# Weight splitting, head order and parameter loads rearranged in the first attention phase of a two-block transformer kernel

## The chip, the cores and the metric

The kernel runs on one core of a Trainium2 chip. The core has five engines that run their own instruction streams in order: TensorE (PE in the profile, with its weight loads as PEld), VectorE (DVE), ScalarE (ACT), GpSimd (POOL) and SyncE (SP, here used only to issue DMAs). They meet at semaphores. The metric is the device time of one execution in microseconds (us); lower is better. Three executions of the kernel before took 3204.54, 3206.93 and 3213.89 us.

## The reference, cut to what matters

A sequence of 256 tokens of width 2048 goes through two transformer blocks, all in float32. The change touches the first half of the first block:

```python
h = rms_norm(x, mix_norm_g)
q, kv, gate_logits, conv_in = jnp.split(h @ w_in, splits, axis=-1)
attn = nsa_attention(q, kv, gates, rel_bias, cmp_pos, cmp_w1, cmp_w2)   # 16 query heads, three branches
conv = conformer_conv(conv_in, conv_w, conv_b, conv_ln_g, conv_ln_b)    # GLU, 31 taps, LayerNorm, swish
x = x + jnp.concatenate([attn, conv], axis=-1) @ w_out
```

The three attention branches of a head (compressed, selected, window) are computed as one: scores, bias, softmax, a gate for each branch, and then the product with the values. `compress_tokens` uses `cmp_w1`, `cmp_w2` and `cmp_pos`, 2 MB of parameters in all as they are loaded (each twice, for both partition halves).

## The kernel before, in words

**Matrix products.** Every large weight matrix is cut into units of 128 partitions by up to 1152 words. A unit goes through four steps. SP loads it into one of four slots of `w_raw`. ACT copies it, rounded, into `w_hi` (`hi`, line 513). DVE or POOL subtracts: `w_lo = w_raw - w_hi` (`lo`, line 776, on DVE; the loop at line 761 on POOL). PE multiplies with both (`unit`, line 1318): for each 128x128 tile one matmul with `w_hi` (line 1329, 512 columns, since the activation is split the same way) and one with `w_lo` (line 1330, 256 columns). A unit of the phases of interest has 8 such pairs. The semaphore `lo_ready[s]` tells PE that a slot is split and SP that `w_raw` of the slot may be loaded again; `unit_used` tells ACT that PE has finished with `w_hi` of a slot; `chunk_out` counts the results that DVE has taken from the banks of PSUM, and `free` (line 1333) makes PE wait for it before it writes a bank again.

**Phases of the first block.** `conv` (32 units), `kv` (24), `gates` (2), `q` (16), then the 16 units of `w_out_conv` (the convolution's rows of `w_out`), woven into the loop over the 16 attention heads, then `w_out`. In the kernel before, POOL makes `w_lo` for all of these but the first three units of `conv` and the phase `w_out`, which DVE makes.

**The head loop.** Each engine has its own loop over `h`, written out by hand:

- PE: `scores(h + 1)` (lines 1478 to 1482), `turns(h - 1)` (eight transposes, line 1316), from `h = UNIT0 = 6` on `conv_unit(h - 6)`, then `values(h - 1)` (lines 1504 to 1509). So the scores are one head ahead.
- DVE: `scores(h)` adds the bias and takes maxima (lines 992 to 997); from h = 7 on `conv_out(h - 7)` adds the result of a unit to x (lines 1021, 1022); `weighted(h - 1)` scales the exponentials by gate over sum (lines 1004, 1006, 1008); in odd heads `y_lo` splits the pair's output (line 1014). Heads 0 to 5 also carry the LayerNorm of the convolution (lines 1030 to 1050).
- ACT: `exps(h)` (line 620), in odd heads `y_hi` (line 634), `turned(h - 1)` copies the transposed weights out of PSUM (lines 627 to 629), from h = 6 on `hi` of unit h - 2.

Units 0 to 10 and 13 of `w_out_conv` all use bank 0. `conv_unit(n)` therefore waits, for n up to 10, until `conv_out(n - 1)` has emptied it: `free("w_out_conv", 0, min(n, 11))`.

**The compression parameters.** SP issues twelve DMAs for them (lines 405 to 407: four times one of 512 KB, one of 8 KB and one of 16 KB) behind the first four units of `conv`. PE needs them in the phase `kv` (line 1435).

## Time and profile before

| | us |
|---|---|
| median of three runs (lowest, highest) | 3206.93 (3204.54, 3213.89) |
| profiled execution, its own time | 3204.54 |
| its span, first to last instruction | 3202.7 |
| PE busy | 2982.5 (93%) |
| DVE busy | 2122.8 (66%) |
| ACT busy | 1296.6 (40%) |
| POOL busy | 210.4 (7%) |
| mean granted clock of TensorE | 0.97 |

The profiled execution's own time is 1.8 us longer than its span, and it is the fastest of the three. A row of the timeline reads: start, duration, engine, line of the kernel, operation, tiles written and read, shapes, count; in square brackets how long the engine had been idle before, and what ended it. "SPq" is the issue of a DMA by SP.

### The profile page before, as it was taken

The numbers are of one execution on the slowest core, as the hardware profiler recorded it, in microseconds if no ns is written. First come the engines' busy times: TensorE is split into PE (matmuls) and PEld (weight loads), VectorE is DVE, ScalarE is ACT, GpSimd is POOL, SyncE is SP. The second block draws the span as 40 slices with busy tenths as digits, with TensorE's granted clock in tenths as the row PEclk, the third lists the DMA queues.
The fourth block names the chain that finished last, engine by engine and source line by source line (L and its number), as shares of the span: only waits on it lengthen the run. The fifth ranks groups of instructions, "written<-read, shape, count | busy, mean of one in ns | idle before, by whom it ended". The sixth has DMA issues, their size and how long they took to land.

```text
span 3202.7 us, 49487 instructions
## 1 busy us (share of the span) xinstructions
PE 2982.5 (93%) x16768; PEld 2556.1 (80%) x16768; DVE 2122.8 (66%) x3199; ACT 1296.6 (40%) x1613; POOL 210.4 (7%) x97
## 2 busy tenths in 40 slices
PE   7998998999999999779999889899998999999998
PEld 6886777888888888658788777777887888888887
DVE  5967756885787686657775566566756665665665
ACT  3324534443333334324443444444334443333332
POOL 4863110000000000000000000000000000000000
PEclk9998898999999999889999999999999999999999
DMA  9653144556555555334445445445554655565653
GB/s 224 178 142 96 40 98 126 184 183 190 177 175 192 180 186 159 114 97 143 143 146 184 145 138 151 139 149 158 184 184 131 195 186 185 181 192 184 188 169 122
DMA packets 595858, 507.25 MB, mean 158 GB/s; under 512 B 90027, under 2 KB 594619, under 8 KB 595131
## 3 DMA queue, kind: packets, MB, share of 16 engines
q1 hardware_dynamic: 594176, 503.61, 52.0%
q0 software_dynamic: 560, 2.12, 0.2%
q8 instruction: 49, 0.80, 0.1%
q10 hardware_dynamic: 1035, 0.40, 0.1%
q14 instruction: 38, 0.31, 0.0%
HBM read 503.88 MB, written 2.12 MB: 158 GB/s over the span
## 4 chain that ended last, share of the span: by engine, by line
PE 80%; DVE 13%; issue 3%; ACT 2%; DVEq 0%; ACTq 0%; DMA 0%
PE banks L1329 49%; PE banks L1330 25%; DVE w_lo L781 3%; DVE arena L797 2%; PE banks L1316 1%; PE banks L1372 1%; DVE hp_f L1008 1%; ACT w_hi L519 1%; DVE arena L1095 1%; PE banks L1364 1%; DVE arena L844 1%; DVE arena L1123 1%; DVE yp L1127 1%; DVE arena L1124 1%; ACT arena L670 0%
## 5 line engine op out<-in xcount | busy, mean ns | idle before, releaser
L1329 PE MATMUL banks<-hp,w_hi 128*128 128x512 f32 x5120 | 1840.2, 403 | 113.3 <-DVE w_lo L781 67.0
L519 ACT ACTIVATE w_hi<-w_raw 128x1024 fp32r<-128x1024 f32 (+2 forms) x960 | 992.1, 1045 | 1320.2 <-PE banks L1330 1142.4
L1330 PE MATMUL banks<-hp,w_lo 128*128 128x256 f32 x5120 | 1443.7, 282 | 0.0
L781 DVE TENSOR_TENSOR w_lo<-w_raw,w_hi 128x1024 fp32r<-128x1024 f32 (+2 forms) x873 | 1031.6, 1205 | 552.8 <-ACT w_hi L519 532.4
L1329 PEld LDWEIGHTS banks<-hp,w_hi 128*128 128x128 f32 x5120 | 972.1, 190 | 367.6 <-issue 70.9
L1330 PEld LDWEIGHTS banks<-hp,w_lo 128*128 128x128 f32 x5120 | 977.4, 191 | 2.4 <-issue 1.9
L1329 PE MATMUL banks<-yp,w_hi 128*128 128x512 f32 x2176 | 780.9, 403 | 6.8 <-DVE yp L1127 5.5
L1330 PE MATMUL banks<-yp,w_lo 128*128 128x256 f32 x2176 | 614.6, 282 | 0.0
L1329 PEld LDWEIGHTS banks<-yp,w_hi 128*128 128x128 f32 x2176 | 415.1, 191 | 110.3 <-DVE yp L1127 6.8
L1330 PEld LDWEIGHTS banks<-yp,w_lo 128*128 128x128 f32 x2176 | 416.6, 191 | 0.1
L797 DVE TENSOR_REDUCE arena<-banks 128x256 f32<-128x512 f32 (+1 forms) x392 | 251.5, 684 | 201.3 <-PE banks L1330 201.0
L766 POOL TENSOR_TENSOR w_lo<-w_raw,w_hi 128x1024 fp32r<-128x1024 f32 x87 | 208.2, 2395 | 220.0 <-ACT w_hi L519 219.9
L1329 PE MATMUL banks<-arena_r,w_hi 128*128 128x512 f32 x272 | 101.0, 410 | 14.7 <-DVE w_lo L781 14.3
L899 DVE SCALAR_TENSOR_TENSOR banks<-arena,vec,banks 128x256 f32<-128x256 f32 x232 | 102.0, 486 | 3.6
L670 ACT ACTIVATE arena<-arena 128x512 f32<-128x512 f32 x44 | 27.8, 633 | 158.2 <-DVE arena L1095 110.0
L1095 DVE SCALAR_TENSOR_TENSOR arena<-arena,vec 128x256 f32<-128x256 f32 x176 | 77.6, 482 | 11.7 <-DVE arena L1089 5.8
L1330 PE MATMUL banks<-arena_r,w_lo 128*128 128x256 f32 x272 | 77.6, 285 | 0.0
L1329 PEld LDWEIGHTS banks<-arena_r,w_hi 128*128 128x128 f32 x272 | 52.5, 193 | 28.5 <-issue 14.3
L1372 PE MATMUL banks<-arena,cst 128*128 128x256 f32 x192 | 49.1, 411 | 18.8 <-ACT arena L579 12.3
L1067 DVE TENSOR_TENSOR x<-banks,x 128x256 f32 (+1 forms) x128 | 53.3, 417 | 17.5 <-PE banks L1330 17.5
L1372 PEld LDWEIGHTS banks<-arena,cst 128*128 128x128 f32 x192 | 38.1, 204 | 27.5 <-ACT arena L579 14.9
L704 ACT ACTIVATE arena<-arena,small 128x128 f32<-128x128 f32 x64 | 28.6, 448 | 72.6 <-DVE small L1175 72.6
(198 smaller groups left out, 1451.3 us busy)
## 6 DMA issues: line engine op xcount, KB each, us to landing
w_raw<-in_w_in SPq DMA_DIRECT2D x480, 256.0 KB, 3.2
w_raw<-in_w_up SPq DMA_DIRECT2D x352, 256.0 KB, 3.6
w_raw<-in_w_ffn_up SPq DMA_DIRECT2D x176, 256.0 KB, 3.4
w_raw<-in_w_ffn_gate SPq DMA_DIRECT2D x176, 256.0 KB, 3.0
w_raw<-in_w_down SPq DMA_DIRECT2D x160, 256.0 KB, 3.0
w_raw<-in_w_ffn_down SPq DMA_DIRECT2D x160, 256.0 KB, 2.9
w_raw<-in_w_out SPq DMA_DIRECT2D x128, 256.0 KB, 3.2
w_raw<-in_w_mla_proj SPq DMA_DIRECT2D x64, 256.0 KB, 2.9
```

What stands on the lines that cost most here:

```text
L519: nc.scalar.activation(w_hi[:, s, 0:n], w_raw[:, s, 0:n], ACT.Copy).then_inc(hi_ready, 1)
L766: nc.gpsimd.tensor_tensor(w_lo[:, s, 0:n], w_raw[:, s, 0:n], w_hi[:, s, 0:n].bitcast(f32), ALU.subtract)\
L781: v.tensor_tensor(w_lo[:, s, 0:n], w_raw[:, s, 0:n], w_hi[:, s, 0:n].bitcast(f32), ALU.subtract)\
L797: v.tensor_reduce(dst, pair(b)[0:rows], X, ALU.add).then_inc(chunk_out, 1)
L844: ins = v.scalar_tensor_tensor(dst[:, t, :], x[:, t, :], vcol(NORM_GAIN[k], t), nv[:, 2, :], ALU.mult, ALU.mult)
L899: ins = v.scalar_tensor_tensor(conv_y[:, t, :] if k == TAPS - 1 else acc, src, w, acc, ALU.mult, ALU.add)
L1008: ins = v.tensor_scalar(e[:, lo_:hi_], e[:, lo_:hi_], c[:, j:j + 1], None, ALU.mult)
L1067: link(v.tensor_tensor(xt, banks[:, c, 0:T], xt, ALU.add))
L1095: ins = v.scalar_tensor_tensor(dst[:, c, :], buf[:, c, k:k + T], vdyn("ffn_conv_w", at_ch[c] + k * 2 * FT), dst[:, c, :], ALU.mult, ALU.add)
L1329: mm(banks[:, b, :], w_hi[:, s, at:at + P], rhs[:, kt, :], start=kt == kt_first, stop=False)
L1330: ins = mm(banks[:, b, 0:T], w_lo[:, s, at:at + P], rhs[:, kt, 0:T], start=False, stop=kt == kt_last)
L1372: ins = mm(banks[:, 4, 0:T], ones, sq[:, t, :], start=t == 0, stop=t == KT - 1)
```

## The change

Four things are rewritten; the arithmetic stays as it is.

1. The loads of `cmp_w1`, `cmp_pos` and `cmp_w2` go from SP's queue to ACT's. ACT issues them after the first normalisation, once `normed_lo` has reached 4, ahead of all of its further work.
2. At the start, POOL makes `w_lo` of all units of `conv`, the first three included. ACT splits units 2 and 3 between the pieces of the normalised activation.
3. For the 16 units of `w_out_conv`, DVE makes `w_lo` and not POOL: one in each of heads 0 to 3, and from head 7 on one in each head ahead of `conv_out`.
4. The head loop is in another order on PE, DVE and ACT, as the rows below show, and so is what follows it.

```diff
--- before.py
+++ after.py
@@ -398,13 +398,6 @@
                     unit("conv", 0, 4 * t + u, [(lambda s, h=h: w_raw[:, s, 0:4 * GC].rearrange(
                         "p (k n) -> p k n", n=GC)[:, :, h * P:(h + 1) * P],
                         rows(w_in, 4 * u, 4, ds(CONV0 + h * CCH + t * P, P))) for h in range(2)])
-                if t == 0:
-                    for half in range(2):
-                        lo, hi_ = half * HD, (half + 1) * HD
-                        for kv, w1 in enumerate((w1k, w1v)):
-                            sp.dma_start(w1[lo:hi_], A["cmp_w1"][0, kv].rearrange("(l d) j -> d l j", d=HD)).then_inc(loaded["cmp"], 16)
-                            sp.dma_start(pos_rows[0:CLEN, kv, half, :], A["cmp_pos"][0, kv]).then_inc(loaded["cmp"], 16)
-                            sp.dma_start(w2[lo:hi_, kv, :], A["cmp_w2"][0, kv]).then_inc(loaded["cmp"], 16)
             for g in range(6):
                 for u in range(4):
                     halves("kv", 0, 4 * g + u, w_in, 4 * u, 4, KV0 + g * GC)
@@ -559,12 +552,12 @@
                 if k == 3:
                     x_squares("x_normed", 2)
                 root(ROOT[k])
-                if between:
-                    between()
                 for b in range(4):
                     act.wait_ge(sem("normed"), 4 * NSPLIT[k] + b + 1)
                     nc.scalar.activation(hp[:, 4 * b:4 * b + 4, 0:T], nrm[:, 4 * b:4 * b + 4, :], ACT.Copy)\
                         .then_inc(sem("normed_hi"), 1)
+                    if between and b < 2:
+                        between(b)
 
             def root(count, nv=nv):
                 act.wait_ge(sem("variance"), count)
@@ -585,9 +578,16 @@
                     hi(ph, i, j)
 
             x_squares("x_transposed", 1)
-            his("conv", 0, 0, 3)
-            norm(0, lambda: hi("conv", 0, 3))
-
+            his("conv", 0, 0, 2)
+            norm(0, lambda b: hi("conv", 0, 2 + b))
+
+            act.wait_ge(sem("normed_lo"), 4)
+            for half in range(2):
+                lo, hi_ = half * HD, (half + 1) * HD
+                for kv, w1 in enumerate((w1k, w1v)):
+                    act.dma_start(w1[lo:hi_], A["cmp_w1"][0, kv].rearrange("(l d) j -> d l j", d=HD)).then_inc(loaded["cmp"], 16)
+                    act.dma_start(pos_rows[0:CLEN, kv, half, :], A["cmp_pos"][0, kv]).then_inc(loaded["cmp"], 16)
+                    act.dma_start(w2[lo:hi_, kv, :], A["cmp_w2"][0, kv]).then_inc(loaded["cmp"], 16)
             def glu_sigmoid(t):
 
                 act.wait_ge(chunk_out, C0["conv"] + 2 * t + 2 + LEAD)
@@ -634,14 +634,14 @@
                 nc.scalar.activation(yp[:, n, 0:T], banks[:, 1, 0:T], ACT.Copy).then_inc(sem("nsa_hi"), 1)
 
             for h in range(NQ):
+                if h >= 3 and h % 2:
+                    y_hi((h - 3) // 2)
                 exps(h)
                 if h == 0:
                     act.wait_ge(sem("conv_centred"), 1)
                     nc.scalar.activation(conv_sq, conv_y, ACT.Square).then_inc(sem("conv_squares"), 1)
                 if h == 2:
                     root(ROOT["conv"], nv_conv)
-                if h >= 3 and h % 2:
-                    y_hi((h - 3) // 2)
                 if h >= 1:
                     turned(h - 1)
                 if h == 3:
@@ -652,10 +652,9 @@
                     nc.scalar.activation(yp[:, CT:KT, 0:T], conv_y, ACT.Copy).then_inc(sem("conv_hi"), 1)
                 if h >= UNIT0:
                     hi("w_out_conv", 0, h - UNIT0 + 4)
+            his("w_out_conv", 0, 14, 16)
             turned(NQ - 1)
-            hi("w_out_conv", 0, 14)
             y_hi(NQ // 2 - 1)
-            hi("w_out_conv", 0, 15)
             first("w_out")
             stream("w_out", post=squares("w_out"))
             norm(1)
@@ -758,8 +757,8 @@
             pool.wait_ge(sem("bias_stored"), 16)
             pool.dma_start(bias_win, bass.AP(bias_d.tensor, 0, [[1, P], [3 * P, NQ], [1, T]])).then_inc(loaded["bias"], 16)
 
-            for ph in ("conv", "kv", "gates", "q", "w_out_conv"):
-                for j in range(3 if ph == "conv" else 0, UPS[ph]):
+            for ph in ("conv", "kv", "gates", "q"):
+                for j in range(UPS[ph]):
                     s = slot_of(ph, j)[0]
                     n = unit_words(ph, j)
                     pool.wait_ge(hi_ready, U0[ph] + j + 1)
@@ -871,7 +870,6 @@
             v.tensor_scalar(vcol("diff_norm_g_2", 0, 2), vcol("diff_norm_g_2", 0, 2), 1.0 - LAM0, None, ALU.mult)
             v.tensor_tensor(small[:, 8:9], vcol("lambda_q1_2"), vcol("lambda_k1_2"), ALU.mult)
             link(v.tensor_tensor(small[:, 9:10], vcol("lambda_q2_2"), vcol("lambda_k2_2"), ALU.mult))
-            lows("conv", 0, 0, 3)
             norm(0)
             dve.wait_ge(sem("normed_lo"), 4)
             link(v.memset(u[:, :, 0:32], 0.0))
@@ -1023,8 +1021,8 @@
 
             for h in range(NQ):
                 scores(h)
-                if h >= UNIT0 + 1:
-                    conv_out(h - UNIT0 - 1)
+                if h >= 3 and h % 2:
+                    y_lo((h - 3) // 2)
                 if h == 0:
                     dve.wait_ge(sem("conv_sum"), 1)
                     link(v.tensor_scalar(nv_conv[:, 0, :], banks[:, 0, 0:T], 1.0 / CCH, None, ALU.mult))
@@ -1048,14 +1046,20 @@
                 if h == 5:
                     dve.wait_ge(sem("conv_hi"), 1)
                     v.tensor_tensor(yp[:, CT:KT, T:], conv_y, yp[:, CT:KT, 0:T].bitcast(f32), ALU.subtract).then_inc(sem("mixed"), 1)
-                if h >= 3 and h % 2:
-                    y_lo((h - 3) // 2)
+                if h < 4:
+                    lo("w_out_conv", 0, h)
+                if h >= UNIT0 + 1:
+                    lo("w_out_conv", 0, h - UNIT0 + 3)
+                    conv_out(h - UNIT0 - 1)
+            lo("w_out_conv", 0, 13)
             conv_out(9)
+            lo("w_out_conv", 0, 14)
             weighted(NQ - 1)
             conv_out(10)
-            y_lo(7)
+            lo("w_out_conv", 0, 15)
             for n in range(11, 14):
                 conv_out(n)
+            y_lo(7)
             first("w_out")
             conv_out(14)
             conv_out(15)
@@ -1524,26 +1528,24 @@
             pe.wait_ge(sem("v_tok"), 2)
             pe.wait_ge(sem("cmp_kv"), 1)
             pe.wait_ge(sem("gates_tok"), 1)
-            scores(0)
-            pe.wait_ge(sem("conv_done"), 1)
-            sums(banks[:, 0, 0:T], conv_y, CT).then_inc(sem("conv_sum"), 1)
             for h in range(NQ):
-                if h < NQ - 1:
-                    scores(h + 1)
+                scores(h)
+                if h == 0:
+                    pe.wait_ge(sem("conv_done"), 1)
+                    sums(banks[:, 0, 0:T], conv_y, CT).then_inc(sem("conv_sum"), 1)
+                if h >= UNIT0:
+                    conv_unit(h - UNIT0)
                 if h >= 1:
                     turns(h - 1)
+                    values(h - 1)
                 if h == 1:
                     pe.wait_ge(sem("conv_squares"), 1)
                     sums(banks[:, 0, T:], conv_sq, CT).then_inc(sem("conv_sum"), 1)
-                if h >= UNIT0:
-                    conv_unit(h - UNIT0)
-                if h >= 1:
-                    values(h - 1)
+            for n in range(10, 13):
+                conv_unit(n)
             turns(NQ - 1)
-            conv_unit(10)
+            conv_unit(13)
             values(NQ - 1)
-            for n in range(11, 14):
-                conv_unit(n)
             conv_unit(14)
             conv_unit(15)
             pe.wait_ge(sem("nsa_lo"), NQ // 2)
```

PE in the middle of the loop, before. Lines 1478 to 1482 are the scores of a head, 1316 its transposes, 1329 and 1330 the pairs of a unit of `w_out_conv`, 1504 to 1509 the product with the values.

```order
L1482 MATMUL banks<-arena 128x7
L1316 MATMUL banks<-cst,hp_f 128x128 [waits nsa_p]
...
L1329 MATMUL banks<-yp,w_hi 128x512 [waits lo_ready2,mixed,chunk_out]
L1330 MATMUL banks<-yp,w_lo 128x256
...
L1504 MATMUL banks<-hp_f,arena 64x256 [waits nsa_pt]
...
L1478 MATMUL banks<-arena 128x256 [waits nsa_pt]
```

PE at the same place in the changed kernel, whose lines are numbered four higher here.

```order
L1482 MATMUL banks<-arena 128x256 [waits nsa_pt]
...
L1486 MATMUL banks<-arena 128x7
L1333 MATMUL banks<-yp,w_hi 128x512 [waits lo_ready2,mixed,chunk_out]
L1334 MATMUL banks<-yp,w_lo 128x256
...
L1320 MATMUL banks<-cst,hp_f 128x128 [waits nsa_p]
...
L1508 MATMUL banks<-hp_f,arena 64x256 [waits nsa_pt]
```

The unit, with its wait for `chunk_out`, has moved from behind the transposes to ahead of them, right behind the scores; the values follow the transposes directly; and the scores are those of the same head, not of the next.

DVE in one head from 7 on, before. Line 997 ends the maxima of a head, 1021 and 1022 are `conv_out`, 1004 to 1008 are `weighted` of the head before.

```order
L997 TENSOR_REDUCE small<-hp_f 128x1
L1021 TENSOR_TENSOR x<-banks,x 128x256 [waits unit_used]
L1022 TENSOR_TENSOR x<-banks,x 128x256 [waits vector_steps]
L1004 RECIPROCAL small<-small 128x6 [waits nsa_exp]
L1006 TENSOR_TENSOR small<-small,arena 128x6 [waits vector_steps]
L1008 TENSOR_SCALAR hp_f<-hp_f,small 128x7 [waits vector_steps]
```

The same head in the changed kernel: 995 ends the maxima, 1002 to 1006 are `weighted`, 780 makes `w_lo`, 1019 and 1020 are `conv_out`.

```order
L995 TENSOR_REDUCE small<-hp_f 128x1
L1002 RECIPROCAL small<-small 128x6 [waits nsa_exp]
L1004 TENSOR_TENSOR small<-small,arena 128x6 [waits vector_steps]
L1006 TENSOR_SCALAR hp_f<-hp_f,small 128x7 [waits vector_steps]
...
L780 TENSOR_TENSOR w_lo<-w_raw,w_hi 128x1024 [waits hi_ready]
L1019 TENSOR_TENSOR x<-banks,x 128x256 [waits unit_used]
L1020 TENSOR_TENSOR x<-banks,x 128x256 [waits vector_steps]
```

`conv_out` has moved to the end of the head, behind `weighted` and a subtraction that was not on this engine.

ACT at the start of `conv` in the changed kernel: line 557 copies the normalised activation, 512 is `hi`, and the DMAs are the compression parameters.

```order
L557 ACTIVATE hp<-arena 128x4x256 [waits normed] x2
L588 DMA yp_f<-in_cmp_w 64x32x64 [waits normed_lo]
L589 DMA arena<-in_cmp_pos 32x64
L590 DMA arena<-in_cmp_w 64x64
...
L512 ACTIVATE w_hi<-w_raw 128x1024 [waits unit_used,raw_ready0]
```

Three DMAs of this kind come four times over; then comes `hi` of unit 4, which before followed the copies directly.

## Rows read from the trace of the kernel before

**Rows 1.** The page, its part 4: the chain that ended last, shares by engine.
```profile
PE 80%; DVE 13%; issue 3%; ACT 2%; DVEq 0%; ACTq 0%; DMA 0%
```
**Rows 2.** Windows: length, busy of PE, PEld, DVE, ACT, POOL, granted clock, DMA, GB/s.
```profile
340.00:440.00 100.00, 87.94 (x447) 71.57 (x447) 63.43 (x165) 42.69 (x151) 23.34 (x10) 0.83 0.18 53
```
**Rows 3.** Waits from 340 to 440 us: total, times, longest.
```profile
PE banks L1316 <- DVE hp_f L1008: 12.1, 10, 2.7
```
**Rows 4.** Timeline of PE, heads 4 and 5, without a unit.
```profile
328.52 1.09 PE L1316 MATMUL banks<-cst,hp_f 128*128 128x128 f32 x8
...
330.82 0.65 PE L1504 MATMUL banks<-hp_f,arena 128*64 128x256 f32 x2 [1.21 <-ACT hp_f L629]
...
334.69 1.09 PE L1316 MATMUL banks<-cst,hp_f 128*128 128x128 f32 x8
```
**Rows 5.** Timeline of PE, head 6 with a unit, and head 14.
```profile
343.32 1.90 PE L1316 MATMUL banks<-cst,hp_f 128*128 128x128 f32 x8 [0.84 <-DVE hp_f L1008]
344.87 0.78 PE L1329 MATMUL banks<-yp,w_hi 128*128 128x512 f32 x1
...
346.90 0.39 PE L1329 MATMUL banks<-yp,w_hi 128*128 128x512 f32 x1
...
348.76 0.65 PE L1504 MATMUL banks<-hp_f,arena 128*64 128x256 f32 x2
...
424.89 1.57 PE L1316 MATMUL banks<-cst,hp_f 128*128 128x128 f32 x8 [2.68 <-DVE hp_f L1008]
```
**Rows 6.** Timeline of DVE: scores, weighted, conv_out, and three subtractions in a row.
```profile
322.09 1.17 DVE L992 SCALAR_TENSOR_TENSOR hp_f<-banks,arena 128x512 f32<-128x512 f32 x4
...
324.37 0.18 DVE L1004 RECIPROCAL small<-small 128x6 f32<-128x6 f32 x1
...
324.79 1.28 DVE L1008 TENSOR_SCALAR hp_f<-hp_f,small 128x7 f32<-128x7 f32 x6
...
338.64 0.42 DVE L1021 TENSOR_TENSOR x<-banks,x 128x256 f32<-128x256 f32 x1 [1.48 <-PE banks L1330]
339.10 0.42 DVE L1022 TENSOR_TENSOR x<-banks,x 128x256 f32<-128x256 f32 x1
...
339.86 3.40 DVE L1008 TENSOR_SCALAR hp_f<-hp_f,small 128x7 f32<-128x7 f32 x6
...
464.31 3.49 DVE L781 TENSOR_TENSOR w_lo<-w_raw,w_hi 128x1024 fp32r<-128x1024 f32 x3
```
**Rows 7.** Timeline of POOL, its first subtraction in the head loop.
```profile
339.84 2.35 POOL L766 TENSOR_TENSOR w_lo<-w_raw,w_hi 128x1024 fp32r<-128x1024 f32 x1 [63.25 <-ACT w_hi L519]
```
**Rows 8.** Timeline of DVE in heads 0 to 3.
```profile
284.02 2.29 DVE L1031 TENSOR_TENSOR arena<-arena,hp_f 128x2048 f32<-128x2048 f32 x1
...
303.69 1.74 DVE L831 RECIPROCAL hp_f<-hp_f 128x256 f32<-128x256 f32 x1
...
311.75 0.19 DVE L1004 RECIPROCAL small<-small 128x6 f32<-128x6 f32 x1
```
**Rows 9.** The chain of waits: the sum of squares between heads 0 and 1.
```profile
292.34 5.15 PE banks L1364 x16
```
**Rows 10.** Timeline of ACT: the end of the last unit of w_out_conv.
```profile
457.01 1.06 ACT L519 ACTIVATE w_hi<-w_raw 128x1024 fp32r<-128x1024 f32 x1 [1.76 <-PE banks L1330]
```
**Rows 11.** Timeline of DVE: the first normalisation's last subtraction.
```profile
41.03 2.44 DVE L849 TENSOR_TENSOR hp<-arena,hp 128x1024 fp32r<-128x1024 f32 x2
```
**Rows 12.** The chain of waits: the bias transform behind unit 3 of conv.
```profile
51.22 0.86 PE banks L1409 x2
```
**Rows 13.** Timeline of SP's issues: first and last three loads of the compression parameters.
```profile
16.48 1.52 SPq L405 DMA_DIRECT2D yp_f<-in_cmp_w  x1
...
37.50 0.61 SPq L405 DMA_DIRECT2D yp_f<-in_cmp_w  x1
38.15 1.67 SPq L406 DMA_DIRECT2D arena<-in_cmp_pos  x1
39.86 0.48 SPq L407 DMA_DIRECT2D arena<-in_cmp_w  x1
```

## The prediction, on record before the changed kernel ran

> **What bounds the kernel now.** I read the page first: TensorE's own matmuls make 80% of the chain that ended last [rows 1], so what the change can win or lose lies where TensorE stands still or runs slowly. The changed code ends with the phase `w_out_conv`, so I read the windows next, then the waits, then the timeline of each engine up to 460 us. In the head loop, between 340 and 440 us TensorE is busy for 87.94 of 100 us at a granted clock of 0.83, which means part of the time at 1.2 and the rest at 2.4 GHz, while VectorE is busy for only 63.43 us [rows 2]. No engine is full there, so the loop is bound by a chain that runs through several engines. The waits name its weak link: ten times the transposes (line 1316) wait for the scaling by VectorE (line 1008), 12.1 us in total [rows 3].
>
> The timeline gives the lengths of the chain's parts. Without a unit of `w_out_conv`, TensorE goes from the transposes of head 4 (328.52) to those of head 5 (334.69) in 6.17 us [rows 4]: transposes, the wait until ScalarE has copied them (values start at 330.82, so 2.30 after), values and the scores of a later head. I call these 6.17 us the "PE leg". With a unit, the transposes of head 6 start at 343.32 and, after a stop of only 0.84 us, they take 1.90 us in place of 1.09 [rows 4, 5]. The first three pairs of the unit take (346.90 - 344.87) / 3 = 0.68 us each and the other five (348.76 - 346.90) / 5 = 0.37 us each. So TensorE is at the lower of its two levels for 3.58 us after the stop. From the transposes of head 5 to those of head 14 there are (424.89 - 334.69) / 9 = 10.02 us a step [rows 4, 5].
>
> VectorE's parts: scores of a head 324.37 - 322.09 = 2.28 us; `weighted` from 324.37 to 324.79 + 1.28, so 1.70 us; `conv_out` from 338.64 to 339.52, so 0.88 us; a subtraction in a row of three 3.49 / 3 = 1.17 us [rows 6]. The same line 1008 takes 3.40 us when it starts at 339.86, 0.02 us after a subtraction on GpSimd that takes 2.35 us [rows 6, 7].
>
> **The change in the loop, heads 6 to 14.** TensorE is in order, and its order is now scores(h), `conv_unit(h - 6)`, transposes(h - 1), values(h - 1). The unit still waits until bank 0 is empty, that is for `conv_out(h - 7)`, and VectorE does this last in its head: scores(h), `y_lo` in every second head, `weighted(h - 1)`, a subtraction, `conv_out(h - 7)`. VectorE can't begin scores(h) before TensorE has finished scores(h). So what ran side by side is now in a row. VectorE's leg is 2.28 + 0.17 + 1.70 + 1.17 + 0.88 = 6.20 us (0.17 for half of a subtraction of the form of line 1022), and behind the waiting unit TensorE holds back the transposes too, although their input was ready 2.05 us earlier.
>
> Then the unit. After a stop of 6.2 us, longer than the 0.84 us that was enough before, I let TensorE run 3.58 us at the lower level: 5.3 pairs at 0.68 and 2.7 at 0.37 us, so 4.6 us. Then the PE leg. One step is 0.1 (two hand-offs) + 6.20 + 4.6 + 6.17 = 17.07 us, against 10.02. Nine steps cost 9 x 7.05 = **63.4 us**. Both ends: with the unit at the upper level throughout (8 x 0.37 = 3.0) a step is 15.5 us and the nine cost 49; with the unit at the lower level throughout (5.4) and the transposes at 1.90 a step is 18.7 us and they cost 78. I take the middle because the stop in front of the transposes in head 6 was followed by just such a stretch.
>
> In this leg `weighted` is priced with line 1008 at 1.28 us, since GpSimd has no work left in the loop [rows 6, 7].
> The Trainium skill (SBUF — State Buffer, section "SBUF: two separate sides") says that GpSimd and a VectorE operation that uses both ports, or has two inputs in SBUF, take a shared pair of ports as an exclusive lock for a whole instruction. By that rule moving the subtraction to VectorE gives back 2.12 us in a head for the 1.17 that it costs, and alone it would speed the loop up; without that rule the step would be 19.2 us. The trace agrees: 3.40 beside GpSimd's 2.35, 1.28 alone.
>
> **Heads 0 to 5.** The scores are no longer one head ahead, so each head pays the PE leg and VectorE's scores and `weighted` one after the other. I walk from the last point that does not change, the end of line 1031 at 286.31 [rows 8]. Subtraction 1.17, scores(1) 2.28, `weighted(0)` 1.70: transposes(0) at 291.5. PE leg with slow transposes 6.17 + 0.8, and the sum of squares, 5.15 [rows 9]: 303.6. VectorE 2.28 + 0.42 + 1.70: transposes(1) at 308.0. PE leg 6.97, then scores(3), `y_lo`, the LayerNorm part 311.75 - 303.69 = 8.06 [rows 8] and `weighted(2)`: transposes(2) at 327.4. Three more steps of 6.97 + 0.1 + 2.28 + 0.17 + 1.70 = 11.2: transposes(5) at 361.0. Before they were at 334.69, so **+26.3 us**, give or take 4 (the slow transposes may be fast, or the values slow as well). The four subtractions of heads 0 to 3 stand in this only once, since later ones lie beside the PE leg.
>
> **Behind the loop.** Before, from transposes(14) at 424.89 to the end of unit 15 at 457.01 there are 32.1 us [rows 5, 10]. Now unit 10 waits for `turned` 2.3, `hi` 1.06 [rows 10], subtraction 1.17 and `conv_out(9)` 0.88: 5.4; then three units 8.9, transposes 1.1, a unit 3.0, values 2.0, two units 5.9. That is 26.3, so **-5.8 us**. The units 10 to 12 now cover VectorE's work for head 15.
>
> **The loads on ScalarE's queue.** ScalarE waits for `normed_lo`, whose fourth part ended at 41.03 + 2.44 = 43.47 [rows 11], then issues twelve DMAs, and only then splits unit 4, whose turn on TensorE came at 51.22 + 0.86 = 52.1 [rows 12]. What one issue costs decides. On SP's queue the issue of a small load (line 406) right behind a large one took 1.67 us; the last three took 40.34 - 37.50 = 2.84 us together [rows 13]. I take that for ScalarE as well: 4 x 2.84 = 11.4, so 54.8. `hi` 1.06, GpSimd 2.35 and hand-offs put TensorE's unit 4 at 58.4, 6.3 us late, and restarting at the lower level costs 4.6 - 3.0 = 1.6. **+8 us**. The near end is 12 x 0.48 = 5.8 us, then the split unit comes 0.8 us late. The far end is the whole stretch that SP needed, 40.34 - 16.48 = 23.9 us [rows 13], when its queue was full of weights; that would be +20. What TensorE may gain ahead of unit 3, since GpSimd no longer runs beside the normalisation, falls into this wait and counts nothing. The three subtractions moved to GpSimd end before TensorE needs them (2.35 each, TensorE takes twice that per unit at the lower level).
> The Trainium skill (DMA: Bandwidth & Descriptors, section "Issuing engines are not separate DMA queues") says that issuing from several engines only saves the sequencer's issue time, which is usually small. By that rule this term would be near 0.8 us and the total 7 us lower; the trace speaks against it with 1.67 us for one issue.
>
> **Sum.** 63.4 + 26.3 - 5.8 + 8 = 91.9 us on the profiled execution's 3204.54 us (1.8 of it outside the span): 3296. That execution was the fastest of three; the median is 2.4 us above it, well inside the range. All later phases run the same code.
>
> **Rivals.**
> - *The issues are cheap.* ScalarE hands the twelve DMAs over in 5.8 us and the term is 0.8. For it speaks 0.48 to 0.61 us for each issue that isn't held [rows 13]; against it the 1.67. Time 3289.
> - *More of the loop at the lower level*, or line 1008 stays slow for another reason. For it: a stop of 6 us instead of 0.84. With steps of 18.7 us, 3310.
> - *The wait for bank 0 doesn't hold*, because VectorE's `conv_out` is early. Then a step is 0.1 + 2.28 + 0.17 + 1.70 + 6.17 = 10.4 us with the unit hidden, nine cost 4, and the total is 3204.5 + 4 + 26.3 - 5.8 + 8 = 3237. Against it the order of the rows on both engines.
> - *The freed port wins: faster.* Line 1008 is what TensorE waits for now [rows 3], and it loses 2.12 us. If VectorE's leg lay beside TensorE's work in each head, the step would fall to TensorE's own 6.17 + 3.0 = 9.2 us, nine steps would give back 7.8 us, and with heads 0 to 5 unchanged the time is 3197. It decides from the point where `conv_out` and `weighted` are done before TensorE has ended its scores; in this order they can't start before.
>
> **Chances.** Forecast 0.70, cheap issues 0.12, more at the lower level 0.10, bank wait without effect 0.05, freed port 0.02, anything else near no change 0.01. The predicted time is 3296. The term of the loop has ends 14 us below and 15 above, heads 0 to 5 are good to 4, the issues to 7 below and 12 above; taken together, not all at one end, 3276 to 3318, which holds the first two rivals too. A difference under 0.3% (10 us) can't be told from none: faster 0.02, same 0.01, slower 0.97.
>
> **What would show it.** Right: in the waits from 370 us on, the first matmul of a unit waits some 6 us for `conv_out` once in each head, and the transposes hardly wait; steps of 17 us; line 1008 at 1.28 us throughout; GpSimd idle once the units of `q` are split; scores of VectorE directly behind scores of TensorE; TensorE idle for some 8 us near 50 us, with ScalarE's queue held in its DMA issues; the phases behind `w_out_conv` as long as before. Wrong: units that start right behind the scores; steps near 10 us; ScalarE done with its twelve issues by 50 us; or a loss that stands in a later phase.

## The result and the profile after: 3.2% slower

The changed kernel takes 3311.76 us (median of four executions, 3299.47 to 3318.31); the kernel before, over four executions, 3205.73 us. The ratio is 1.0324, with a 95% interval from 1.0286 to 1.0363. The profiled execution of the changed kernel took 3313.78 us, 109.2 us more than that of the kernel before. The forecast was 3296 in a range from 3276 to 3318: the direction was right and so was the place of the loss; its size was short by 17 us (91.9 forecast for 109.2 measured between the profiled executions).

Line numbers have moved: L1316 (transposes) is now L1320, L1329 and L1330 (the unit) are L1333 and L1334, L1364 (first sums) is L1368, L1008 (scaling) is L1006, L1022 (the end of `conv_out`) is L1020, L992 (scores on VectorE) is L990, L519 (`hi`) is L512. The windows of the changed kernel (length, busy of PE, PEld, DVE, ACT, POOL, granted clock, DMA, GB/s), first the stretch of [rows 2], then heads 0 to 5, then heads 6 to 14:

```profile
340.00:440.00 100.00, 58.56 (x267) 45.36 (x268) 40.11 (x128) 33.35 (x104) 0.00 (x0) 0.67 0.07 22
289.60:385.00 95.40, 56.76 (x220) 42.30 (x220) 45.95 (x128) 33.64 (x106) 0.00 (x0) 0.62 0.08 23
385.00:540.00 155.00, 88.57 (x435) 71.97 (x436) 53.52 (x176) 43.22 (x153) 0.00 (x0) 0.77 0.11 31
```

TensorE was busy for 87.94 of these 100 us before; now it is for 58.56, and VectorE has fallen as well, from 63.43 to 40.11. When every engine is less busy, the work has been put in a row. The waits from 385 to 540 us (waiting engine and line, releaser, total, times, longest) name the links of that row:

```profile
DVE hp_f L990 <- PE banks L1486: 95.2, 9, 11.4
PE banks L1333 <- DVE x L1020: 55.6, 9, 6.3
PE banks L1508 <- ACT hp_f L629: 10.8, 9, 1.2
```

VectorE waits for TensorE's scores and TensorE's unit waits for `conv_out`, each nine times in nine heads. Of the wait of [rows 3] 1.1 us is left, once. In heads 0 to 5, from 289.6 to 385 us, the transposes wait for the scaling, where before, from 278 to 335 us, they waited 9.6 us in all:

```profile
PE banks L1320 <- DVE hp_f L1006: 31.5, 5, 12.5
```

One step of the loop in the timeline of the changed kernel, first PE from one set of transposes to the next, then VectorE inside it:

```profile
437.15 1.03 PE L1320 MATMUL banks<-cst,hp_f 128*128 128x128 f32 x8
439.39 0.65 PE L1508 MATMUL banks<-hp_f,arena 128*64 128x256 f32 x2 [1.20 <-ACT hp_f L629]
...
442.96 0.36 PE L1486 MATMUL banks<-arena 64*128 64x7 f32 x2
449.31 0.80 PE L1333 MATMUL banks<-yp,w_hi 128*128 128x512 f32 x1 [5.99 <-DVE x L1020]
...
450.12 0.63 PE L1333 MATMUL banks<-yp,w_hi 128*128 128x512 f32 x1
...
450.76 0.63 PE L1333 MATMUL banks<-yp,w_hi 128*128 128x512 f32 x1
...
453.81 0.39 PE L1333 MATMUL banks<-yp,w_hi 128*128 128x512 f32 x1
...
454.16 1.03 PE L1320 MATMUL banks<-cst,hp_f 128*128 128x128 f32 x8
```

```profile
443.36 1.18 DVE L990 SCALAR_TENSOR_TENSOR hp_f<-banks,arena 128x512 f32<-128x512 f32 x4 [11.07 <-PE banks L1486]
...
446.06 1.27 DVE L1006 TENSOR_SCALAR hp_f<-hp_f,small 128x7 f32<-128x7 f32 x6
447.25 1.21 DVE L780 TENSOR_TENSOR w_lo<-w_raw,w_hi 128x1024 fp32r<-128x1024 f32 x1
448.39 0.41 DVE L1019 TENSOR_TENSOR x<-banks,x 128x256 f32<-128x256 f32 x1
448.84 0.42 DVE L1020 TENSOR_TENSOR x<-banks,x 128x256 f32<-128x256 f32 x1
```

TensorE stops for 5.99 us, while VectorE does scores, scaling, subtraction and `conv_out` one after the other. The unit that follows takes 454.16 - 449.31 = 4.85 us, its pairs 0.64 us apart (450.76 - 450.12), that is at the lower level, and only the last (454.16 - 453.81 = 0.35) at the upper one.

To tell where each kernel of this study gains or loses, I read four points off its timeline: the start of the first sums, of the transposes of heads 5 and 14, and of the sum of squares ahead of the next normalisation (the row that the line `norm` of TensorE makes, 496.33 us before, 604.61 after). The first column is the stretch up to the first sums. All in us:

```
kernel                      start   heads 0-5  heads 6-14   behind   next norm at
before                     278.12     56.57      90.20      71.44      496.33
after                      289.60     95.41     154.69      64.91      604.61
loads_on_sync              279.24     94.81     154.62      64.92      593.59
conv_out_first             289.42     95.57     124.55      64.93      574.47
scores_ahead               290.30     62.32      80.64      69.92      503.18
before_without_lookahead   278.59     87.93     130.75      71.06      568.33
before_lo_on_vector        278.93     67.93     122.17      72.51      541.54
before_lo_one_head_later   277.34     66.76      70.01      67.64      481.75
combined                   280.04     66.84      69.87      66.82      483.57
filled_heads_1_to_5        291.30     86.14     154.40      64.93      596.77
filled_heads_1_to_15       290.92     89.39     137.58      64.93      582.82
lo_later_filled            277.33     58.05      68.00      67.67      471.05
```

By this the change costs 11.5 + 38.8 + 64.5 - 6.5 = 108.3 us up to the next norm, and 0.9 us in all the rest. The start of the first sums differs by up to 1.9 us between kernels that share all code up to there (289.42 to 291.30), so read differences of 2 us or less as none; whole times differ far more, and the last section shows part of the reason.

### The profile page after: what moved, and what is told of

Read it like the earlier page. It is cut to its first block, busy times and chain, and to the rows that moved or that the text cites. A ratio compares the mean times of both kernels' runs of the same rounds, so it can differ in the third digit from the quotient of the medians.

```text
span 3312.0 us, 49487 instructions
## 1 busy us (share of the span) xinstructions
PE 3002.6 (91%) x16768; PEld 2570.6 (78%) x16768; DVE 2118.6 (64%) x3212; ACT 1297.0 (39%) x1613; POOL 180.1 (5%) x84
## 4 chain that ended last, share of the span: by engine, by line
PE 79%; DVE 14%; issue 3%; ACT 2%; ACTq 1%; DVEq 0%; DMA 0%; POOL 0%
PE banks L1333 48%; PE banks L1334 24%; DVE w_lo L780 3%; DVE arena L796 2%; PE banks L1376 1%; PE banks L1320 1%; ACT w_hi L512 1%; DVE arena L1099 1%; DVE arena L843 1%; PE banks L1368 1%; DVE hp_f L1006 1%; DVE hp_f L990 1%; PE banks L1482 1%; DVE arena L1127 0%; DVE yp L1131 0%
## 5 line engine op out<-in xcount | busy, mean ns | idle before, releaser
L1333 PE MATMUL banks<-hp,w_hi 128*128 128x512 f32 x5120 | 1842.1, 403 | 122.8 <-DVE w_lo L780 67.1
L512 ACT ACTIVATE w_hi<-w_raw 128x1024 fp32r<-128x1024 f32 (+2 forms) x960 | 991.7, 1045 | 1299.7 <-PE banks L1334 1125.1
L1334 PE MATMUL banks<-hp,w_lo 128*128 128x256 f32 x5120 | 1445.4, 282 | 0.0
L780 DVE TENSOR_TENSOR w_lo<-w_raw,w_hi 128x1024 fp32r<-128x1024 f32 (+2 forms) x886 | 1047.1, 1205 | 566.0 <-ACT w_hi L512 546.3
L1333 PEld LDWEIGHTS banks<-hp,w_hi 128*128 128x128 f32 x5120 | 973.4, 190 | 377.8 <-issue 79.3
L1334 PEld LDWEIGHTS banks<-hp,w_lo 128*128 128x128 f32 x5120 | 978.7, 191 | 2.1 <-issue 1.7
L1333 PE MATMUL banks<-yp,w_hi 128*128 128x512 f32 x2176 | 789.1, 406 | 63.5 <-DVE x L1020 56.5
L1334 PE MATMUL banks<-yp,w_lo 128*128 128x256 f32 x2176 | 619.3, 285 | 0.0
L1333 PEld LDWEIGHTS banks<-yp,w_hi 128*128 128x128 f32 x2176 | 418.5, 192 | 168.0 <-DVE x L1020 57.6
L1334 PEld LDWEIGHTS banks<-yp,w_lo 128*128 128x128 f32 x2176 | 420.9, 193 | 0.1
L765 POOL TENSOR_TENSOR w_lo<-w_raw,w_hi 128x1024 fp32r<-128x1024 f32 x74 | 177.9, 2408 | 78.4 <-ACT w_hi L512 78.4
L1333 PE MATMUL banks<-arena_r,w_hi 128*128 128x512 f32 x272 | 100.9, 410 | 14.7 <-DVE w_lo L780 14.4
L990 DVE SCALAR_TENSOR_TENSOR hp_f<-banks,arena 128x512 f32<-128x512 f32 (+1 forms) x64 | 18.8, 357 | 140.6 <-PE banks L1486 140.5
L1334 PE MATMUL banks<-arena_r,w_lo 128*128 128x256 f32 x272 | 77.5, 285 | 0.0
L1333 PEld LDWEIGHTS banks<-arena_r,w_hi 128*128 128x128 f32 x272 | 52.4, 193 | 28.6 <-issue 14.5
L620 ACT ACTIVATE hp_f<-hp_f,small 128x7 f32<-128x7 f32 (+2 forms) x96 | 37.5, 391 | 82.4 <-DVE small L995 82.4
```

The costliest lines, as they stand in the source:

```text
L512: nc.scalar.activation(w_hi[:, s, 0:n], w_raw[:, s, 0:n], ACT.Copy).then_inc(hi_ready, 1)
L620: ins = nc.scalar.activation(e[:, lo:hi_], e[:, lo:hi_], ACT.Exp, bias=m[:, j:j + 1], accum_out=l[:, j:j + 1])
L765: nc.gpsimd.tensor_tensor(w_lo[:, s, 0:n], w_raw[:, s, 0:n], w_hi[:, s, 0:n].bitcast(f32), ALU.subtract)\
L780: v.tensor_tensor(w_lo[:, s, 0:n], w_raw[:, s, 0:n], w_hi[:, s, 0:n].bitcast(f32), ALU.subtract)\
L990: ins = v.scalar_tensor_tensor(dst, src, HD ** -0.5, b, ALU.mult, ALU.add)
L1333: mm(banks[:, b, :], w_hi[:, s, at:at + P], rhs[:, kt, :], start=kt == kt_first, stop=False)
```

## Experiments

**The loads back on SyncE's queue.**

```diff
 # SyncE, behind the units of tile 0
+                if t == 0:
+                    for half in range(2):  ... the twelve dma_start of before, on sp
 # ScalarE, behind norm(0)
-            act.wait_ge(sem("normed_lo"), 4)
-            for half in range(2):  ... the same twelve, on act
```

> The changed kernel with one part undone: the twelve loads of the compression parameters are issued on SyncE's queue again, behind the units of tile 0; everything else stays. Theory (the 11.5 us by which the first sums of the phase come late, 278.12 to 289.60, are ScalarE standing in twelve issues of 10.8 us in front of the split of unit 4): ScalarE splits unit 4 directly behind the fourth part of the normalisation, TensorE's stop in front of unit 4 goes, the sums start near 279 and the whole is 9 to 12 us shorter than the changed kernel, near 3303. Rival A (the splits of units 2 and 3 that were moved between ScalarE's copies, and the subtractions moved to GpSimd, cost the time, since the fourth low half of the normalised input ended at 46.31 in place of 43.47): less than 3 us is won, 3311 or more. Rival B (SyncE's weights come later again): unit 8 or later stops instead, and half of the gain is lost.

Measured: the first sums start at 279.24 in place of 289.60 us, so the move costs 10.4 us, and 11.0 us are left at the next norm. The total is 3288.73 us, 1.0248 [1.0216, 1.0281] times before. Only some 11 of the 23 us between this total and that of the changed kernel belong to the loads: between the two profiled executions 12.7 us lie in a later phase whose code is the same (last section). What the loads did, in the changed kernel's timeline of ACT:

```profile
46.34 0.71 ACTq L588 DMA_DIRECT2D yp_f<-in_cmp_w  x1
47.08 1.48 ACTq L589 DMA_DIRECT2D arena<-in_cmp_pos  x1
48.60 0.50 ACTq L590 DMA_DIRECT2D arena<-in_cmp_w  x1
...
56.64 0.47 ACTq L590 DMA_DIRECT2D arena<-in_cmp_w  x1
57.56 3.90 ACT L512 ACTIVATE w_hi<-w_raw 128x1024 fp32r<-128x1024 f32 x4 [12.51 <-issue]
```

and in its timeline of PE, the first matmul of unit 4:

```profile
61.19 0.77 PE L1333 MATMUL banks<-hp,w_hi 128*128 128x512 f32 x1 [9.16 <-POOL w_lo L765]
```

Twelve issues take 57.11 - 46.34 = 10.8 us of ScalarE's time, those of `cmp_pos` (line 589) 1.4 to 1.5 us each. TensorE stops for 9.16 us. The wait names GpSimd, which had itself waited 18.53 us for ScalarE's split and only passes on its delay. The Trainium skill (DMA: Bandwidth & Descriptors, section "Issuing engines are not separate DMA queues") calls the time to initiate a DMA usually small relative to the DMA; here it is 10.8 us on an engine that others wait for, and nearly the whole term. With the loads on SyncE that stop is absent. Rival A falls: in this kernel the low half of the normalised input is just as late (46.16 against 46.31), and the start is only 1.1 us later than before, which these points can't tell from nothing. Rival B falls too: no later unit stops up to 90 us.

**`conv_out` first on VectorE.**

```diff
                 scores(h)
+                if h >= UNIT0 + 1:
+                    conv_out(h - UNIT0 - 1)
...
                     lo("w_out_conv", 0, h - UNIT0 + 3)
-                    conv_out(h - UNIT0 - 1)
```

> The changed kernel with one part undone: in the head loop VectorE does the residual sum of the previous w_out_conv unit (which empties bank 0) directly behind the scores of the head, ahead of the scaling and the subtraction; TensorE's order stays scores, unit, transposes, values. Theory (the step of 17.19 us is a chain VectorE scores, scaling, subtraction, bank 0, then TensorE's unit and the rest): the unit may start 1.70 + 1.17 + 0.17 = 3.0 us earlier, scaling lies beside the unit, the step falls to about 14.1 us, nine steps win 28 us, total near 3286, heads 0 to 5 unchanged. Rival A (clock: a shorter stop also keeps TensorE at its upper level): the step falls below 13 us and more than 38 us are won, under 3276. Rival B (the wait for bank 0 is not what the step waits for): less than 5 us.

Measured: 154.69 - 124.55 = 30.1 us less in heads 6 to 14, a step of 13.8 us; nothing elsewhere up to the next norm. Total 3273.08 us, 1.0213 [1.0174, 1.0252]. The first matmul of a unit now waits so (PE, timeline):

```profile
450.46 0.80 PE L1334 MATMUL banks<-yp,w_hi 128*128 128x512 f32 x1 [3.25 <-DVE x L1020]
```

The stop shrinks by 2.7 us and the scaling disappears beside the unit. Even 3.25 us of stop lets the level fall: the first matmul still takes 0.80 us. But the lower level lasts a little less long. The transposes behind this unit start at 454.78, so the unit takes 4.32 us in place of 4.85, and that is why the step fell to 13.8 and not 14.1. Rival A, a step below 13 us, did not come: the clock gave back some 0.5 us a step, not more.

**TensorE's scores one head ahead again.**

```diff
+            scores(0)
...
             for h in range(NQ):
-                scores(h)
-                if h >= UNIT0:
-                    conv_unit(h - UNIT0)
+                if h < NQ - 1:
+                    scores(h + 1)
                 if h >= 1:
                     turns(h - 1)
-                    values(h - 1)
...
+                if h >= UNIT0:
+                    conv_unit(h - UNIT0)
+                if h >= 1:
+                    values(h - 1)
```

> The changed kernel with one part undone: TensorE's order in the body of the head loop is that of before (the scores of head h+1 first, then transposes, unit, values); VectorE's and ScalarE's order, the subtraction on VectorE, the loads on ScalarE and the order behind the loop stay as changed. Theory (TensorE's order alone makes the loss of heads 0 to 14; VectorE's bank-emptying sum at the end of its head costs little once the scores are one head ahead): heads 0 to 5 come back to within 2 us of before and the step of the loop to 9.5 to 10.3 us against 10.02 before and 17.19 after, so 3313.8 - 38.8 - 64.5 to -70 = 3204 to 3213. Rival (VectorE's order makes half of the loop's loss, the unit waits for bank 0 in this order too): steps of 13 us or more and a total of 3238 or more.

Measured: 3205.26 us, 1.0004 [0.9982, 1.0025], the time of before. Heads 6 to 14 take 80.64 us, a step of 8.96: less than before and less than expected. Heads 0 to 5 take 62.32, so 5.8 above before, not 2. At the next norm 101 of the 108 us are back (604.61 to 503.18) with the loads still on ScalarE. VectorE's order hurts only together with TensorE's: kept here, it leaves the loop 9.6 us shorter than before. So the 30.1 us of conv_out_first and the 64.5 us of the loop are not separate parts that add up.

**The look-ahead alone taken from the kernel before.**

```diff
-            scores(0)
...
-                if h < NQ - 1:
-                    scores(h + 1)
+                scores(h)
```

> The kernel before with one thing taken from the change: TensorE does the scores of head h, not of head h+1, at the start of the body; then transposes, unit, values as before. GpSimd keeps the subtractions, VectorE its order, SyncE the loads. Theory (the missing look-ahead alone makes the loss of heads 0 to 5, and most of the loop's): from the first sums to the transposes of head 5 it is 90 to 97 us, against 56.6 before and 95.4 after; a step of the loop is 1.9 (scores) + 2.3 + 0.9 + 1.7 to 3.8 on VectorE + 2.0 (transposes) + 3.0 to 4.6 (unit) + 2.0 (values) = 14 to 17.5 us, against 10.02 and 17.19. Rival (it is the unit ahead of the transposes, behind its wait for bank 0, that makes the loop's loss): a step of 12 us or less.

Measured: heads 0 to 5 take 87.93 us, heads 6 to 14 130.75 (14.5 a step); 3268.09 us, 1.0202 [1.0163, 1.0241]. The missing look-ahead costs 31.4 us in heads 0 to 5 (the stretch is 2 us under what was expected) and 40.6 of the loop's 64.5 us. The rival, that the unit's place ahead of the transposes makes the loop's loss, asked for a step of 12 us or less and falls as it was put. 24 us of the loop's loss are left for the unit's place, the late `conv_out` and the subtraction together; this run doesn't part them.

**Stops of TensorE filled in heads 1 to 5.**

```diff
                 scores(h)
+                if h in WARM:      # {1: 8, 2: 7, 3: 22, 4: 7, 5: 7}
+                    for n in range(WARM[h]):
+                        mm(banks[:, 2 + 2 * ((h + 1) % 3), 0:T], ones, c_("cos"), start=True, stop=True)
```

> The changed kernel with work added: in heads 1 to 5 TensorE does 7 or 8 (22 in head 3, where it waits longest) extra matmuls of 256 columns directly behind the scores, while it would wait for VectorE's scaling anyway; they write an unused bank and nothing reads them. Theory (the 12.5 us that heads 0 to 5 took beyond the forecast are TensorE's own work at the lower level, entered through its stops): with the stops filled the granted clock of the stretch from the first sums to the transposes of head 5 rises from 0.62 to 0.8 or more, the transposes take 1.09 in place of 1.97 us, values and scores half, and although work is added the stretch is 5 to 12 us shorter than 95.4 us. Rival (the stretch is long because VectorE and ScalarE are in a row, whatever the level of TensorE): the stretch is 95 us or longer by what the added matmuls stick out.

Measured: 51 matmuls more (each leaves two records), and the stretch is 9.3 us shorter (95.41 to 86.14). The total is 3294.54 us, 1.0309 [1.0274, 1.0343], from two executions: with 1.0324 [1.0286, 1.0363] for the changed kernel, the totals can't tell the two apart, and the reading rests on the stretch. The granted clock of heads 0 to 5 (the window from the first sums to the transposes of head 5, to be read against 0.62 above):

```profile
291.30:377.44 86.14, 69.60 (x322) 54.12 (x322) 45.99 (x128) 33.70 (x106) 0.00 (x0) 0.88 0.09 25
```

Its timeline of PE, two sets of transposes:

```profile
344.66 1.09 PE L1320 MATMUL banks<-cst,hp_f 128*128 128x128 f32 x8 [2.79 <-DVE hp_f L1006]
...
356.50 1.09 PE L1320 MATMUL banks<-cst,hp_f 128*128 128x128 f32 x8 [0.85 <-DVE hp_f L1006]
```

The same two sets of transposes and what follows them in the changed kernel:

```profile
344.84 1.97 PE L1320 MATMUL banks<-cst,hp_f 128*128 128x128 f32 x8 [12.47 <-DVE hp_f L1006]
348.02 1.12 PE L1508 MATMUL banks<-hp_f,arena 128*64 128x256 f32 x2 [1.20 <-ACT hp_f L629]
...
351.55 0.70 PE L1482 MATMUL banks<-arena 64*128 64x256 f32 x2
...
357.54 1.97 PE L1320 MATMUL banks<-cst,hp_f 128*128 128x128 f32 x8 [4.07 <-DVE hp_f L1006]
...
360.71 1.11 PE L1508 MATMUL banks<-hp_f,arena 128*64 128x256 f32 x2 [1.20 <-ACT hp_f L629]
...
364.50 1.22 PE L1482 MATMUL banks<-arena 64*128 64x256 f32 x2
```

Values take 3.53 and 3.79 us here (351.55 - 348.02, 364.50 - 360.71) against 2 at the upper level, as shown below, and in the second case the scores (1.22 for two matmuls, against 0.70) are slow as well. In the filled kernel the first heads are still partly at the lower level, at a clock of 0.78 from 291.30 to 323.67 us, and the last two at the upper one:

```profile
356.50:377.44 20.94, 16.29 (x94) 12.74 (x94) 12.42 (x35) 9.33 (x33) 0.00 (x0) 1.00 0.00 1
```

```profile
358.79 0.65 PE L1508 MATMUL banks<-hp_f,arena 128*64 128x256 f32 x2 [1.20 <-ACT hp_f L629]
...
360.81 0.70 PE L1482 MATMUL banks<-arena 64*128 64x256 f32 x2
```

There the values take 2.02 us (360.81 - 358.79). Adding useless work made the stretch shorter, so in it the level is a cause and not only a companion of the waits.

**The loop's stops filled too.**

```diff
-            WARM = {1: 8, 2: 7, 3: 22, 4: 7, 5: 7}
+            WARM = {1: 8, 2: 7, 3: 22, 4: 7, 5: 7, **{n: 10 for n in range(6, 16)}}
```

> The kernel of filled heads 1 to 5, and in heads 6 to 15 ten more extra matmuls directly behind the scores, while TensorE waits for bank 0. Theory (in a step of 17.19 us the unit runs at the lower level for 3.58 us because of the stop of some 6 us before it, as the prediction took it, 4.6 in place of 3.0 us): the unit takes 3.0 us, the transposes 1.09, and the step falls by 1.6 to 3 us to 14 to 15.6; from the transposes of head 5 to those of head 14 it is 15 to 27 us less than 154.7. Rival (the level in the loop costs nothing, since the bank wait hides it): step 17 us or more.

Measured: heads 6 to 14 take 137.58 us, 17.1 less; a step is 15.3 us. The fill of head 6 stands ahead of the transposes of head 5 and lengthens the stretch before by 3.2 us (89.39 against 86.14), so 14 us of the 17 are left at the next norm. The total is 3287.85 us, 1.0288 [1.0251, 1.0325], from two executions. In PE's timeline the fill and the start of a unit:

```profile
447.47 4.58 PE L1536 MATMUL banks<-cst 128*128 128x256 f32 x20
453.87 0.50 PE L1333 MATMUL banks<-yp,w_hi 128*128 128x512 f32 x1 [1.82 <-DVE x L1020]
```

and the window of the loop, at a clock of 1.00:

```profile
385.00:539.00 154.00, 127.22 (x705) 103.63 (x704) 63.06 (x199) 46.73 (x157) 0.00 (x0) 1.00 0.15 42
```

The unit ends at 456.79 and takes 2.92 us in place of 4.85. That is the restart term of the prediction (4.6 against 3.0), shown by itself: 1.9 us in each step.

**The subtractions moved to VectorE in the kernel before.** First with each unit's subtraction in the head in which ScalarE splits it, then one head later, as the change has it:

```diff
-            for ph in ("conv", "kv", "gates", "q", "w_out_conv"):      # GpSimd
+            for ph in ("conv", "kv", "gates", "q"):
...                                                                     # VectorE, at the end of a head
+                if h < 4:
+                    lo("w_out_conv", 0, h)
+                if h >= UNIT0:
+                    lo("w_out_conv", 0, h - UNIT0 + 4)
# one head later:  if h >= UNIT0 + 1:  lo("w_out_conv", 0, h - UNIT0 + 3)
```

> The kernel before with one part of the change alone: the subtractions of the sixteen w_out_conv units are done by VectorE, as the last thing of each head, not by GpSimd. Theory (GpSimd's 2.35 us subtraction holds VectorE's line 1008 at 3.40 in place of 1.28 us, and TensorE's transposes wait 12.1 us for it in the loop): line 1008 takes 1.28 us throughout, the transposes do not wait, the step of heads 6 to 14 falls from 10.02 to 9.2 us, nine steps win 7 us: 3197 to 3200. Rival A (the subtraction of 1.17 us on VectorE comes late for the unit and its wait takes the place of the old one): within 3 us of before. Rival B (VectorE becomes the bound): slower by 5 us or more.

> The kernel before with the subtractions of w_out_conv on VectorE again, but each one head later than in the run before_lo_on_vector, as the change has them. There VectorE waited 58.5 us in all, up to 7.7 us at a time, for ScalarE's split of the same head, with the next head's scores behind it, and the step was 13.5 us. Theory (that wait was the harm, and without GpSimd the scaling takes 1.28 us): the wait goes, the step of heads 6 to 14 is 8.4 to 9.5 us, under the 10.02 of before; from the transposes of head 5 to those of head 14 76 to 85 us. Rival (VectorE cannot carry the subtraction in this order): a step of 10.2 us or more.

Measured: the first is slower than before, 3235.64 us, 1.0084 [1.0058, 1.0111], a step of 13.6 us; the second faster, 3180.26 us, 0.9950 [0.9928, 0.9972], a step of 7.8 us. The theory of 3197 to 3200 us for the first missed. It is slower as rival B had it, but not for its reason, since VectorE is not full (busy 48.30 of the 110 us from 360 to 470): I had priced the wait as late for the unit and not asked what is queued behind it on VectorE. From the waits of the first kernel, 360 to 470 us:

```profile
DVE w_lo L781 <- ACT w_hi L519: 58.5, 8, 7.7
```

and one case in its timeline of DVE:

```profile
408.35 1.22 DVE L781 TENSOR_TENSOR w_lo<-w_raw,w_hi 128x1024 fp32r<-128x1024 f32 x1 [7.73 <-ACT w_hi L519]
```

ScalarE's split waits for TensorE to finish the unit that used the slot, VectorE waits for the split, and the next head's scores stand behind VectorE's wait: a circle through three engines, once a head. A head later the split is long done, and the line is absent from the waits of the loop (344 to 414 us). The window of the second kernel's loop:

```profile
361.00:407.00 46.00, 46.00 (x290) 37.68 (x289) 36.04 (x118) 27.38 (x99) 0.00 (x0) 1.00 0.24 69
```

TensorE is busy for 46.00 of 46.00 us at a clock of 1.00. The loop is now bound by TensorE's own work, 7.7 us a step.

The scaling takes 1.28 us in both kernels where [rows 6] shows 3.40 beside GpSimd. The step falls by 2.2 us, where my sum had let it fall by 0.8, to 9.2: with the wait of [rows 3] the stop goes, and with the stop the lower level.

**A version from the good parts.** The changed kernel with the edits of scores_ahead and of loads_on_sync, and on VectorE and GpSimd:

```diff
-            for ph in ("conv", "kv", "gates", "q"):                    # GpSimd
-                for j in range(UPS[ph]):
+            for ph in ("conv", "kv", "gates", "q", "w_out_conv"):
+                for j in range(4 if ph == "w_out_conv" else UPS[ph]):
...                                                                     # VectorE
                 scores(h)
-                if h >= 3 and h % 2:
-                    y_lo((h - 3) // 2)
+                if h >= UNIT0 + 1:
+                    conv_out(h - UNIT0 - 1)
...
-                if h < 4:
-                    lo("w_out_conv", 0, h)
                 if h >= UNIT0 + 1:
                     lo("w_out_conv", 0, h - UNIT0 + 3)
-                    conv_out(h - UNIT0 - 1)
+                if h >= 3 and h % 2:
+                    y_lo((h - 3) // 2)
```

> The changed kernel with TensorE's scores one head ahead again, the twelve loads on SyncE's queue again, VectorE's bank-emptying sum directly behind the scores, and the subtractions of the first four w_out_conv units on GpSimd; the subtractions of the units 4 to 15 stay on VectorE, a head late, and so does the order behind the loop. Theory (the loads cost 11 us and TensorE's order the rest; VectorE taking the subtractions over is a gain of about 1 us a head): first sums near 279, heads 0 to 5 as before (56.6), loop 72 to 81 us against 90.2, behind it as before or 2 us less; the point at which the next phase's norm starts is 10 to 18 us before the 496.3 of before, total 3185 to 3195. Rival (the shorter loop of scores_ahead came from its own order, not from the subtractions): loop 88 us or more, total within 5 us of before.

Measured: 3180.35 us, 0.9950 [0.9929, 0.9971], in all stretches within 3 us of before_lo_one_head_later. So what remains of the change beside the subtractions (the order of the first splits, the order behind the loop) is worth no more than these 3 us either way. The forecast of 56.6 us for heads 0 to 5 missed: it took 66.84. Three windows of this kernel:

```profile
315.00:326.00 11.00, 9.32 (x33) 6.92 (x33) 6.83 (x20) 8.02 (x18) 0.00 (x0) 0.50 0.00 0
326.00:347.00 21.00, 18.59 (x66) 13.79 (x66) 10.48 (x35) 9.05 (x32) 0.00 (x0) 0.50 0.01 1
357.00:420.00 63.00, 62.43 (x392) 51.05 (x390) 47.50 (x156) 38.92 (x137) 0.00 (x0) 1.00 0.24 69
```

From 315 to 347 us the clock is 0.50, the lower level throughout, and a head takes 10.46 us in place of the 6.17 of [rows 4], though TensorE stands still only 1.2 us in it. In its timeline of PE the stretch begins behind a stop of 5.99 us:

```profile
315.48 1.97 PE L1319 MATMUL banks<-cst,hp_f 128*128 128x128 f32 x8 [5.99 <-DVE hp_f L1006]
...
336.42 1.97 PE L1319 MATMUL banks<-cst,hp_f 128*128 128x128 f32 x8
339.59 1.11 PE L1507 MATMUL banks<-hp_f,arena 128*64 128x256 f32 x2 [1.20 <-ACT hp_f L629]
```

**That stretch filled.** In before_lo_one_head_later:

```diff
+                if h == 3:
+                    filler(14)            # bank 0, 256 columns, read by nobody
                 if h >= 1:
                     turns(h - 1)
+                if 2 <= h < UNIT0:
+                    filler(3)
```

> The kernel of before_lo_one_head_later with work added: 14 extra matmuls of 256 columns on TensorE in its stop of 5.99 us in front of the transposes of head 2, and three (about 1.2 us) in each stop between transposes and values of heads 1 to 4; they write bank 0, which is unused there, and nothing reads them. Without them TensorE ran 32 us at the lower level from there on (granted clock 0.50 from 315 to 347 us in the kernel combined, which runs the same order there), busy for 18.6 of 21 us, at 10.46 us a head. Theory (the stops let the level fall and the small stops of 1.2 us keep it there): clock 0.95 or more from head 2 on, steps of heads 3 to 5 6.2 to 6.6 us, the stretch from the first sums to the transposes of head 5 12 us shorter, 55 us against 66.8, and the whole 10 to 13 us faster than that kernel, near 3168. Rival A (the level falls from another cause, such as load elsewhere on the chip): steps stay at 10.4 us. Rival B (VectorE binds here at once): steps of 8 us or more.

Measured: heads 0 to 5 take 58.05 us in place of 66.76, the next norm starts at 471.05, 25.3 us before that of the kernel before. 3176.89 us against 3204.28 beside it: 0.9908 [0.9880, 0.9935]: faster than the kernel before and, by the point at the next norm, the earliest of all kernels here. Whether the total also beats the unfilled version (0.9950 [0.9928, 0.9972]) is open. Against the unfilled version the points say 10.7 us; the medians, taken on different occasions, say 3.4 and their ratios to before 13. The total of 3168 that was expected is missed by 9. The level is up (PE busy 18.31 of 20):

```profile
315.00:335.00 20.00, 18.31 (x114) 14.48 (x112) 17.75 (x53) 16.96 (x50) 0.00 (x0) 1.00 0.09 27
```

Of the three steps from head 2 to head 5 two are 6.1 and 6.2 us and the middle one is 7.95, so it was 58 and not 55 us. In the middle one TensorE waits for ScalarE's copies of the transposed weights:

```profile
325.32 0.65 PE L1511 MATMUL banks<-hp_f,arena 128*64 128x256 f32 x2 [1.69 <-ACT hp_f L629]
```

ScalarE is busy there without a break from 317.3 to 325.3 us, with two table loads of 1.28 us, the sigmoid of the convolution (line 649) and the exponentials of a head ahead of the copies. VectorE, busy for 17.75 of the 20 us, is not what this step waits for, so rival B did not come.

## Why the prediction was right, and where it was not

**The loop: right.** 64.5 us against 63.4, a step of 17.19 against 17.07. (The 0.17 us for half of a subtraction of 0.42 should have been 0.21, which changes nothing.) Taken from the rows above, VectorE's leg is 449.31 - 443.3 = 6.0 (I had 6.20), the unit 4.85 (4.6), the rest 443.3 - 437.15 = 6.2 (6.17). Both causes in the sum were shown apart: `conv_out` behind the scaling (30.1 us come back when it is moved), and the restart at the lower level (17.1 us come back when the stop is filled). The rival "more of the loop at the lower level" would have given nearly the measured total, 3310, but by steps of 18.7 us, which did not occur.

**Heads 0 to 5: the step that failed.** The term was +26.3 us "give or take 4" and measured +38.8. The transposes of head 0 came at 302.99, just where the sum has them once the 11.5 us of the start are added. Then the gaps: 18.75 us for the 16.5 forecast, 23.1 for 19.4, and 12.70, 14.94 and 12.53 for three times 11.2. I had priced the lower level for the transposes alone, 0.8 us in a head, and called slow values a possibility inside the 4 us. In fact each stop of 4 to 12 us put the transposes and the values at the lower level, and in two heads the scores as well. In the five heads the values take 3.80, 3.79, 3.53, 3.79 and 3.37 us in place of 2.02, which is 8.2 us more, and the scores of two heads 3.6 in place of 1.9, which is 3.3 more. That is 11.5 of the 12.5 us. In the loop I had charged a restart in full behind a stop of 6 us; the same reasoning applied to heads 0 to 5, where the stops are as long, would have given it. Filling the stops brought 9.3 us back, but 4.2 of them are the slow transposes, which the forecast had counted; 5.1 are of the part that it had not. In the first three heads of the filled kernel the values still take 3.3 to 3.8 us. The total lies in the range all the same, and that is partly luck: this term missed its own bound of 4 by 8.5 us, and the range held it because it had been widened for the loop and the issues, which used 1 and 3.5 us of their 15 and 12.

**The loads: right in kind, 3.5 us short.** The issues took 10.8 us (11.4 forecast). But the fourth `normed_lo` ended at 46.31, not at 43.47 as in [rows 11]. In the changed kernel's timelines of DVE and POOL:

```profile
32.62 1.67 DVE L843 SCALAR_TENSOR_TENSOR arena<-x,vec,arena 128x256 f32<-128x256 f32 x4
...
35.34 5.90 DVE L843 SCALAR_TENSOR_TENSOR arena<-x,vec,arena 128x256 f32<-128x256 f32 x4
```

```profile
34.82 5.35 POOL L765 TENSOR_TENSOR w_lo<-w_raw,w_hi 128x1024 fp32r<-128x1024 f32 x2 [8.84 <-ACT w_hi L512]
```

Four scalings of the normalisation take 5.90 us instead of 1.67, because GpSimd now does the first subtractions beside them. Before, GpSimd's one subtraction at that time (28.85 to 31.18 us) stood beside line 832, which took 1.82 us where it now takes 0.42; that gives 1.4 of the 4.2 us back, and 2.8 remain. I had said that these subtractions end in time for TensorE and had not asked what they do to VectorE. The Trainium skill (SBUF — State Buffer, section "SBUF: two separate sides") names just this case, a VectorE operation with two inputs in SBUF against GpSimd, and I had applied the rule only to the loop. The trace agrees, with 5.90 against 1.67 us. The remaining 0.7 us are less than these points tell.

**Behind the loop: right**, -6.5 against -5.8. **The rest: right**, 0.9 against 0.

**The freed port**, given a chance of 0.02, was not what the change did, but the experiments show that it was there to be had. My sum gave it 7.8 us and a time of 3197 (which left out the +8 of the loads and the -5.8 behind the loop); with the change's subtractions and the old order of TensorE the loop gains 20.2 us (90.20 to 70.01), heads 0 to 5 lose 10.2, and the whole gains 15.5 (3180.26 against 3195.73 beside it). The sum took TensorE's 6.17 + 3.0 as a floor of 9.2 us. But the 6.17 contain 1.2 us of waiting for ScalarE, which a unit between transposes and values fills; 7.7 is measured.

## What to carry to other kernels

When work moves to another engine, ask first what is queued behind it there: the same subtraction, one head earlier or later on VectorE, made the kernel 0.8% slower or 0.5% faster. A look-ahead in an in-order engine is worth more than the idle time that it hides, since each stop here also slowed what came after it; price values, scores and units behind every stop alike, not the first instruction only. And read points of the timeline, not totals, when two kernels differ in one stage.

## What the runs showed of the hardware

**A lower level that stays.** In combined TensorE is at 1.2 GHz for 32 us while it is busy 18.59 of 21 us; it went there behind a stop of 5.99 us. The kernel before runs the same order on TensorE, with a stop of 5.98 us in front of the transposes of head 2 as well and stops of 1.2 and 1.7 us behind it. There the scores that follow take 1.9 us again, and the next transposes are at the upper level:

```profile
321.90 1.09 PE L1316 MATMUL banks<-cst,hp_f 128*128 128x128 f32 x8
```

The Trainium skill (TensorE: Matmul & The Clock Gate, section "Part 1: The HAM clock gate (the "warmup" mystery)") says that the array comes back to its upper level after it has been busy for a while. In the loop it did so within every unit; in this stretch it did not for three heads, until the first unit ran. What tells the two kernels apart was not found. In before_lo_one_head_later, where it stays as long, filling the stops cures it.

**One phase with two lengths at the same granted clock.** Between two later sums of squares (starting at 2393.55 and 3165.33 us before) all kernels run the same code, and it takes 771 to 773 us in some profiled executions (before, after, before_lo_on_vector, before_lo_one_head_later, lo_later_filled) and 759 to 760 in the others. A window of the kernel before:

```profile
2600.00:3150.00 550.00, 549.74 (x3111) 476.45 (x3111) 339.38 (x414) 216.45 (x219) 0.00 (x0) 1.00 0.58 184
```

and the same window of combined:

```profile
2600.00:3150.00 550.00, 549.62 (x3159) 479.85 (x3158) 344.53 (x426) 219.93 (x225) 0.00 (x0) 1.00 0.58 184
```

TensorE is full and its clock 1.00 in both, and one does 1.5% more matmuls. These 12 us are about half of the spread that the executions of the kernel before show (3194.85 to 3219.19 in one set). Between the profiled executions of loads_on_sync and of the changed kernel they make more of the difference than the loads do; for the executions without a profile that is not shown. Both lengths were seen on one and the same chip (771.6 us in before_lo_one_head_later, 759.1 in combined), so the chip is not the cause. Each kernel was profiled once, so whether a kernel keeps its length is not known, and the cause is open.
